# The first modulation formed by feature block, with the first two projection units run block by block behind it

## The diff under test

The weights of the first two parts of the modulation are laid out by feature block: one load of 1 MB brings, for block b, all eight pieces of the 128 shift columns and the 128 scale columns. VectorE sums six of the eight pieces of a block (256 wide), and TensorE adds the other two pieces and sums over partitions. The modulation, `h_hi` and `h_lo` of a block are formed while the next blocks are summed, and TensorE runs the six matmuls of units 0 and 1 for a block when its `h_lo` is there. Units 0 and 1 have weight slots of their own (`sx_hi`, `sx_lo`), so units 2 and 3 are split into `w_hi` and `w_lo` without a wait for them. x is loaded in four pieces, its row statistics and scaling come before the sums on VectorE, and the square-root function is called once early on ScalarE. `hf` moves from VectorE to ScalarE. The clear of the accumulator is GpSimd's first work. Unit 1 no longer stands between unit 0 and the turn of dt.

```diff
+ON_PE = 2
...
+        def weights(slot):
+            return w_hi[:, slot], w_lo[:, slot]
...   (loads)
-            sp.dma_start(x_tok[:], arrays["x"]).then_inc(x_in, 16)
-            for k in range(8):
-                sp.dma_start(ada0[:, k], arrays["ada"][k]).then_inc(ada0_in[k], 16)
-            for k in range(8):
-                sp.wait_ge(ada0_steps, k + 1)
-                sp.dma_start(ada0[:, k], arrays["ada"][8 + k]).then_inc(ada0_in[k], 16)
-            for u in range(4):
-                sp.dma_start(raw[:, u], arrays["stream"][u]).then_inc(raw_landed[u], 16)
+            for t in range(NT):
+                sp.dma_start(x_tok[:, t], arrays["x"][:, t]).then_inc(x_in[t], 16)
+            def load_first(b):
+                if b >= 4:
+                    sp.wait_ge(mod0_sums, b - 3)
+                sp.dma_start(ada0[:, b % 4], arrays["ada_first"][b]).then_inc(ada0_in[b % 4], 16)
+            def first_units(us):
+                for u in us:
+                    sp.dma_start(raw[:, u], arrays["stream"][u]).then_inc(raw_landed[u], 16)
+            first_units((0,))
+            load_first(0)
+            load_first(1)
+            first_units((1,))
+            for b in range(2, DB):
+                load_first(b)
+            first_units((2, 3))
...   (GpSimd)
-            pool.wait_ge(setup, 1)
-            split(0, 0, 0, 16)
-            split(1, 1, 1, 16)
-            pool.wait_ge(row_stats, 4)
-            pool.wait_ge(h_lo_ready, DB)
             nc.gpsimd.memset(ssd_acc[:], 0.0).then_inc(acc_cleared, 1)
-            for u in range(2, UNITS):
+            for u in range(4):
+                split(u, u, 16, *((sx_hi[:, u], sx_lo[:, u]) if u < 2 else weights(u % 2)))
+            for u in range(4, UNITS):
                 pool.wait_ge(units_done, 1 + u - 1)
-                split(u, u % 4, u % 2, 16 * (u // 4 + 1))
+                split(u, u % 4, 16 * (u // 4 + 1), *weights(u % 2))
...   (TensorE)
-            def mod_sum(m):
-                pe.wait_ge(ada0_steps, 8 * (m + 1))
-                for b in range(DB):
-                    mm = nc.tensor.matmul(ps[:, 2, 8 * m + b:8 * m + b + 1], acc0[:, m, b * P:(b + 1) * P],
-                                          ones[:, 0:1], start=True, stop=True)
-                mm.then_inc(mod0_sums, 1)
-            mod_sum(0)
             pe.wait_ge(row_scaled, 4)
             for b in range(DB):
...   (the transposes of x)
-            mod_sum(1)
-            unit(0, 0, 0, each=(h_lo_ready, 1, 1))
+            def mod_sum(b):
+                pe.wait_ge(ada0_in[b % 4], 16 * (b // 4 + 1))
+                pe.wait_ge(cact_ready, 1)
+                if b >= 2:
+                    pe.wait_ge(mod0_ready, 2 * b - 3)
+                for m in range(2):
+                    out, cols = ps[:, 2 - b % 2, 2 * b + m:2 * b + m + 1], slice(m * P, (m + 1) * P)
+                    for k in range(KT - ON_PE, KT):
+                        nc.tensor.matmul(out, ada0[:, b % 4, k, cols], small[:, k:k + 1], start=(k == KT - ON_PE),
+                                         stop=False, skip_group_check=True)
+                    if m == 0:
+                        pe.wait_ge(ada0_steps, (KT - ON_PE) * (b + 1))
+                    mm = nc.tensor.matmul(out, acc0[:, b % 2, cols], ones[:, 0:1], start=False, stop=True,
+                                          skip_group_check=True)
+                mm.then_inc(mod0_sums, 1)
+            def first_tiles(k):
+                pe.wait_ge(h_lo_ready, k + 1)
+                for u, bank in ((0, 0), (1, UNIT_BANKS[2])):
+                    if k == 0:
+                        pe.wait_ge(split_done, u + 1)
+                    w = slice(k * P, (k + 1) * P)
+                    nc.tensor.matmul(ps[:, bank], sx_hi[:, u, w], h_hi[:, k], start=(k == 0), stop=False,
+                                     skip_group_check=True)
+                    nc.tensor.matmul(ps[:, bank], sx_hi[:, u, w], h_lo[:, k], start=False, stop=False,
+                                     skip_group_check=True)
+                    mm = nc.tensor.matmul(ps[:, bank], sx_lo[:, u, w], h_hi[:, k], start=False, stop=(k == KT - 1),
+                                          skip_group_check=True)
+                    if k == KT - 1:
+                        mm.then_inc(units_done, 1)
+            for b in range(DB):
+                mod_sum(b)
+                if b >= 2:
+                    first_tiles(b - 2)
+            first_tiles(DB - 2)
+            first_tiles(DB - 1)
...
-                conv(0)
                 if first:
                     turn_dt()
+                else:
+                    conv(0)
                 conv(1)
...   (ScalarE)
+            act.wait_ge(setup, 3)
+            A(small[:, 20:21], eps[:, 0:1], ACT.Sqrt)
             for t in range(NT):
+                act.wait_ge(x_in[t], 16)
...
-            act.wait_ge(mod0_ready, 2)
             act.wait_ge(xn_ready, DB)
             for b in range(DB):
+                act.wait_ge(mod0_ready, 2 * b + 2)
+                if b >= 2:
+                    act.wait_ge(h_lo_ready, b - 1)
+                A(hf[:, b % 2], xn[:, b], ACT.Identity, bias=mod[:, b:b + 1], scale=coef[:, 0, b:b + 1])
                 A(h_hi[:, b], xn[:, b], ACT.Identity, bias=mod[:, b:b + 1],
                   scale=coef[:, 0, b:b + 1]).then_inc(h_hi_ready, 1)
...   (VectorE; ada_start(0), the row scaling and ada_start(1) stood in this order before)
+            def ada_start(b):
+                n = (KT - ON_PE) * b
+                dve.wait_ge(ada0_in[b % 4], 16 * (b // 4 + 1))
+                if b >= 2:
+                    dve.wait_ge(mod0_sums, b - 1)
+                for k in range(KT - ON_PE):
                     if k == 0:
+                        TS(acc0[:, b % 2], ada0[:, b % 4, k], small[:, k:k + 1], None, ALU.mult).then_inc(ada0_steps, 1)
                     else:
+                        dve.wait_ge(ada0_steps, n + k)
+                        STT(acc0[:, b % 2], ada0[:, b % 4, k], small[:, k:k + 1], acc0[:, b % 2], ALU.mult,
                             ALU.add).then_inc(ada0_steps, 1)
+            def take_first_mod(b):
+                by_part = "p (m b) -> p m b"
+                dve.wait_ge(mod0_sums, b + 1)
+                TT(mod[:, 0:16].rearrange(by_part, m=2)[:, :, b], ps[:, 2 - b % 2, 2 * b:2 * b + 2],
+                   col("ada_b", 0, 16).rearrange(by_part, m=2)[:, :, b], ALU.add).then_inc(mod0_ready, 1)
+                dve.wait_ge(mod0_ready, 2 * b + 1)
+                STT(coef[:, 0, b:b + 1], mod[:, 8 + b:9 + b], 1.0, col("g_pre", b, 1), ALU.add,
+                    ALU.mult).then_inc(mod0_ready, 1)
+            def first_lo(b):
+                dve.wait_ge(h_hi_ready, b + 1)
+                TT(h_lo[:, b], hf[:, b % 2], h_hi[:, b].bitcast(F32), ALU.subtract).then_inc(h_lo_ready, 1)
...   (reciprocal of the row norms, row scaling)
+            for b in range(DB + 2):
                 if b < DB:
+                    ada_start(b)
+                if 1 <= b <= DB:
+                    take_first_mod(b - 1)
+                if b >= 2:
+                    first_lo(b - 2)
```

More of the change, by code:

```diff
@@ L180, in build @@
         g = area(FREE + 32 * KB, FREE + 112 * KB)
+        xn = g("xn", [P, DB, S])
         x_tok = g("x_tok", [P, NT, D])
[L182 to L186, removed]
+        ada0 = g("ada0", [P, 4, KT, 2 * P])
+        acc0 = g("acc0", [P, 2, 2 * P])
+        junk = g("junk", [P, D])
+        hf = g("hf", [P, 2, S])
+        sx_hi = at("sx_hi", FREE + 112 * KB, [P, 2, UW], F32R)
+        sx_lo = at("sx_lo", FREE + 120 * KB, [P, 2, UW], F32R)
         g = area(FREE + 32 * KB, END)
@@ L256, in build @@
         tab_in = sem("tab_in")
-        x_in = sem("x_in")
-        ada0_in = [sem(f"ada0_in{i}") for i in range(8)]
+        x_in = [sem(f"x_in{i}") for i in range(NT)]
+        ada0_in = [sem(f"ada0_in{i}") for i in range(4)]
         setup = sem("setup")
@@ L268, in build @@
         xn_ready = sem("xn_ready")
-        hf_ready = sem("hf_ready")
         h_hi_ready = sem("h_hi_ready")
@@ L433, in load_ada @@
                 sp.wait_ge(ada_steps, 1 + 16 * a + max(n - 2, 0))
-                src = arrays["ada"][bass.ds(16 + 8 * a + n // 2, 1)].rearrange("m p w -> (m p) w")
+                src = arrays["ada"][bass.ds(8 * a + n // 2, 1)].rearrange("m p w -> (m p) w")
                 sp.dma_start(ada_raw[n % 3][:], src[:, n % 2 * S:(n % 2 + 1) * S]).then_inc(ada_in[n % 3], 16)
@@ L463, in _, with split @@
         def _(pool):
-            def split(u, raw_slot, slot, landed):
+            def split(u, raw_slot, landed, hi, lo):
                 pool.wait_ge(raw_landed[raw_slot], landed)
@@ L467, in split @@
                     w = slice(hv * S, (hv + 1) * S)
-                    ins = nc.gpsimd.tensor_scalar(w_hi[:, slot, w], raw[:, raw_slot, w], 1.0, 1.0, ALU.mult,
-                                                  ALU.mult).then_inc(split_hi, 1)
```

(41 more changed lines are left out.)

## The program it belongs to

```python
c_act = jax.nn.silu(c)
mod = c_act @ ada_w + ada_b                       # 1024 x 6144 weights
sh1, sc1, gt1, sh2, sc2, gt2 = jnp.split(mod, 6, axis=-1)
h = rmsnorm(x, mix_pre_g) * (1.0 + sc1) + sh1
proj = h @ w_in                                   # every column of w_in needs all of h
z, xbc, dt_raw, sc_b, sc_c, sc_h, gates = split(proj)
...                                               # convolutions, chunked scan, gates, FFN,
                                                  # then a Fourier and attention block
```

## Where the time went without the edit

| what | before |
|---|---|
| time, median of 3 runs | 1561.02 us (1560.79 to 1561.41) |
| profiled execution | 1561.39 us, span 1559.6 us |
| TensorE busy | 1504.3 us, 96% of the span |
| VectorE busy | 800.7 us, 51% |
| ScalarE busy | 542.0 us, 35% |
| GpSimd busy | 974.2 us, 62% |
| chain that ended last, TensorE's share | 92% |
| mean granted TensorE clock | 0.989 of full speed |

### Its profile

One profiled execution on the slowest core, in us unless ns is written; L12 is line 12 of the kernel. 1 busy time (PEld: TensorE's weight loads), 2 busy tenths in 40 slices (PEclk: granted clock), 3 DMA queues, 4 the chain that ended last, 5 costly groups with the idle time before them and its releaser, 6 DMA issues.

```text
span 1559.6 us, 21459 instructions
## 1 busy us (share of the span) xinstructions
PE 1504.3 (96%) x7486; PEld 1229.7 (79%) x7486; DVE 800.7 (51%) x964; ACT 542.0 (35%) x859; POOL 974.2 (62%) x949
## 2 busy tenths in 40 slices
PE   3899999999999999999899999999899999999998
PEld 3688888888888888877688888888678888888876
DVE  5647666576566557331645555400373573836534
ACT  3353461362263121111522222200343645545432
POOL 1565666665765778676577777766557554545442
PEclk9899999999999999999899999999899999999999
DMA  8243433533533334224132222322342221111231
GB/s 334 83 132 106 142 122 129 162 113 110 186 108 113 105 133 162 95 82 149 57 105 94 94 94 94 107 96 95 104 164 94 68 68 68 67 67 67 74 116 54
DMA packets 65610, 172.08 MB, mean 110 GB/s; under 512 B 5616, under 2 KB 22128, under 8 KB 64912
## 3 DMA queue, kind: packets, MB, share of 16 engines
q1 hardware_dynamic: 45792, 151.47, 28.3%
q10 hardware_dynamic: 19760, 19.86, 4.0%
HBM read 167.05 MB, written 4.26 MB: 110 GB/s over the span
## 4 chain that ended last, share of the span: by engine, by line
PE 92%; DVE 4%; issue 1%; POOL 1%; DMA 1%; ACT 0%; SPq 0%; DVEq 0%; POOLq 0%
PE ps L501 17%; PE ps L504 17%; PE ps L503 17%; PE ps L518 6%; PE ps L520 6%; PE ps L519 6%; PE ps L792 3%; PE ps L793 3%; PE ps L794 3%; PE ps L940 2%; PE ps L966 2%; PE ps L952 1%; DVE acc L1539 1%; PE ps L689 1%; DVE xr L1890 1%
## 5 line engine op out<-in xcount | busy, mean ns | idle before, releaser
L468 POOL TENSOR_SCALAR w_hi<-raw 128x512 fp32r<-128x512 f32 x472 | 324.0, 705 | 560.4 <-PE ps L504 266.4
L473 POOL TENSOR_TENSOR w_lo<-raw,w_hi 128x512 fp32r<-128x512 f32 x472 | 655.3, 1410 | 0.0
L501 PE MATMUL ps<-h_hi,w_hi 128*128 128x512 f32 x984 | 390.2, 397 | 5.4 <-DVE h_lo L1565 4.2
L504 PE MATMUL ps<-h_hi,w_lo 128*128 128x512 f32 x984 | 384.1, 390 | 0.0
L503 PE MATMUL ps<-h_lo,w_hi 128*128 128x512 f32 x984 | 383.8, 390 | 0.0
L501 PEld LDWEIGHTS ps<-h_hi,w_hi 128*128 128x128 f32 x984 | 185.2, 188 | 49.2 <-issue 8.4
L504 PEld LDWEIGHTS ps<-h_hi,w_lo 128*128 128x128 f32 x984 | 185.1, 188 | 39.1
L503 PEld LDWEIGHTS ps<-h_lo,w_hi 128*128 128x128 f32 x984 | 185.4, 188 | 38.7 <-issue 1.4
L518 PE MATMUL ps<-h_hi,w_hi 128*128 128x512 f32 x368 | 148.4, 403 | 0.4 <-POOL w_lo L473 0.4
L520 PE MATMUL ps<-h_hi,w_lo 128*128 128x512 f32 x368 | 143.7, 390 | 0.0
L519 PE MATMUL ps<-h_lo,w_hi 128*128 128x512 f32 x368 | 143.4, 390 | 0.0
(11 more groups left out here) (259 smaller groups left out, 2332.6 us busy)
## 6 DMA issues: line engine op xcount, KB each, us to landing
raw<-stream SPq DMA_DIRECT2D x236, 512.0 KB, 3.2
ada_raw<-ada SPq DMA_DIRECT2D x64, 256.0 KB, 3.5
ada<-ada SPq DMA_DIRECT2D x16, 512.0 KB, 9.1
abc<-acs_dram ACTq DMA_DIRECT2D x16, 512.0 KB, 6.5
x_tok<-x SPq DMA_DIRECT2D x1, 2048.0 KB, 8.1
xr<-x_classes ACTq DMA_DIRECT2D x1, 2048.0 KB, 10.2
x_dram<-xr ACTq DMA_DIRECT2D x1, 2048.0 KB, 10.8
x_res<-x_dram ACTq DMA_DIRECT2D x2, 1024.0 KB, 7.7
```

The costliest lines, as they stand in the source:

```text
L468: ins = nc.gpsimd.tensor_scalar(w_hi[:, slot, w], raw[:, raw_slot, w], 1.0, 1.0, ALU.mult, ALU.mult).then_inc(split_hi, 1)
L473: ins = nc.gpsimd.tensor_tensor(w_lo[:, slot, w], raw[:, raw_slot, w], w_hi[:, slot, w].bitcast(F32), ALU.subtract)
L501: nc.tensor.matmul(ps[:, bank], w_hi[:, slot, w], x_hi[:, k0 + k], start=start and k == 0, stop=False)
L504: mm = nc.tensor.matmul(ps[:, bank], w_lo[:, slot, w], x_hi[:, k0 + k], start=False, stop=stop and k == tiles - 1)
```

## A guess before measuring

Bound by TensorE behind the opening, so unit 2's start counts: first column sum by 24.5 us, six blocks 25, splits 3, last block off TensorE near 56, unit 2 about 57 instead of 58.52; 1559.5 us, range 1554.5 to 1565.

## Timing with the edit

The edit hardly moved the run time (+0.29%).

The changed kernel takes 1566.07 us (median of 7 runs, 1564.08 to 1567.62) against 1561.31 us (7 runs, 1560.79 to 1561.81): ratio 1.0029, 95% interval 1.0017 to 1.004, slower by about 4.8 us by the medians. The profiled execution took 1566.23 us, with a span of 1564.4 us against 1559.6. Its seven runs fall into two groups by the granted clock averaged over the run: four at 0.981 to 0.982 took 1566.07 to 1567.62 us, three at 0.988 took 1564.08 to 1565.49. The kernel before has no such split: its 44 runs beside the experiments lie at 0.988 to 0.991.

A forecast was written before the change was run, and what follows sets the result against it.

The forecast's parts named there:

- The place of the loss or gain: End of the opening: unit 2 would start its dense stream at about 57 us instead of 58.52, gaining about 1.5 us.
- the order of steps: Opening: scaling of x done by 15 to 16.5 us, transposes and copies 7 us later, then sums block by block.
- VectorE's own price: Block work on VectorE: multiply and five steps 3.0 us, modulation 0.45, low part 0.72, so 4.15 us a block.
- the low part: Last piece of VectorE's work on each block, forming `h_lo`: put at 0.72 us.
- The strongest way to the other side: Block work: TensorE at half clock, three blocks' tail ends 3.5 us later, 1564 us; only slower overall has a chance, 0.24.
- freed time: TensorE and DMA in the opening: the time the change frees there was said never to be the limit; no size.
- The tail: After VectorE's last block: the block leaves TensorE near 56 us, dt's turn awaits its evacuation, unit 2 starts at about 57.
- what GpSimd's splits cost VectorE: Block sums beside the splits of units 2 and 3: small VectorE steps stretch, 293 to 719 ns; 3 us charged.
- the row scaling: Early opening, moved ahead of all sums: done by 15 to 16.5 us, beside a GpSimd split.
- the first column sum: Start of TensorE's block sums, after the eight transposes and copies: by 24.5 us.

## Afterwards

### Why the prediction was wrong

**What was right.** The place of the loss or gain (the start of unit 2, the first unit that the change leaves alone), the order of steps, and VectorE's own price in the main: 3.73 us for an undisturbed block where 4.15 was forecast, the low part 684 ns as before. The strongest way to the other side, a half clock through the block work, is what happened in four of seven runs, with 1566.07 us measured against the 1564 named for it.

**The step that failed: TensorE had no term.** The forecast let VectorE pace the blocks at 4.15 us and said of TensorE that its freed time "was never the limit"; in its way to the other side it charged a half clock only to the tiles (matmuls of 128x512) of the last three blocks, 3.5 us. It had no term for the column sums, the one-column matmuls that add up a block over the partitions. Each block has six of them, which the trace shows as 12 records (entries of the profile) of about 0.21 us at half clock; with six tiles at 0.43 us a block takes TensorE 5.12 us, against VectorE's 3.73. From 29.6 to 62 us TensorE sets the chain alone, and unit 2 starts at 63.50 us instead of the forecast 57. With eight of the 12 records left out (two of the eight pieces missing from the sum) the work behind units 0 and 1 starts 3.0 us earlier and the kernel takes 1564.0 us.

**The tail was mis-sized too.** With those records left out VectorE's last step ended near 53.1 us, about the 53 that the forecast adds up to (24.5, 25 and 3 us), and unit 2 still started at 60.48 and not at 57. That 53 came out is in part luck: six blocks 0.42 us cheaper each made up for splits that cost 1.7 us more than the 3 charged. From there to unit 2 the forecast had 4 us; from the last column sum at 53.28 it took 7.2, most of it at half clock. In the kernel with all column sums and the splits of units 2 and 3 made to wait, in a run at full clock there, it took 6.7 us from the last column sum at 48.69 to unit 2 at 55.43, because the last block's scaling, rounding, low part (1.24 us, beside a split) and tiles follow one another. No run has the tail at full clock and without a split, so how short it can be stays open.

**The other mis-sized term: what GpSimd's splits cost VectorE.** The forecast charged 3 us. With eight of the 12 records left out, the two blocks beside the splits of units 2 and 3 took 12.19 us instead of 7.46, 4.7 us more, and the kernel was still slower than before (ratio 1.001, interval 1.0001 to 1.002). With these splits made to wait as well, unit 2 started at 54.63 instead of 60.48 us and the time fell from 1564.0 to 1558.8 us. A step with two tensor inputs went from 0.49 to as much as 1.39 us, close to the length of one GpSimd subtract (1.4 us on average). On this the Trainium skill's page "SBUF — State Buffer", section "Who interferes with whom", says that a VectorE instruction with two SBUF inputs contends with a GpSimd instruction that reads SBUF, and not with one that only writes it. The trace agrees in the first half; the second half no run here shows. Instructions with one tensor input stretched as well: a block's first step from 0.35 to 0.70 us, and the row scaling, forecast to end by 16.5 us, took 5.11 instead of 2.74 us beside the split of unit 0 and ended at 18.4. That cost little: the first column sum started at 24.27 us, where 24.5 was forecast, as soon as the transposes (18.53 to 24.43) left TensorE free and without a wait for their last copies.

**The main cause.** The changed kernel is slower because TensorE, at half clock, needs 5.12 us a block where VectorE needs 3.73; behind this limit stands a second one, VectorE beside GpSimd's splits, and either alone keeps the gain away. In runs where the clock stays down the first gives 1566 to 1568.7 us whether or not the splits wait. Where the clock rises early the second paces, and the changed kernel still takes 1564.1 to 1565.5 us. The table gives medians; its first two rows sort the runs of a kernel by their mean granted clock (0.981 to 0.983 against 0.988 to 0.991):

| | splits of units 2 and 3 early | splits wait for the last column sum |
|---|---|---|
| all column sums, clock stays low | 1566.7 us (4 runs) | 1566.9 us (4 runs) |
| all column sums, clock rises early | 1564.6 us (3 runs) | 1557.7 us (6 runs) |
| column sums cut to 4 records of 12 | 1564.0 us (10 runs) | 1558.8 us (10 runs) |

Traces stand behind the upper left cell, the middle right one and the lower two. For the middle left cell the trace is that of the changed kernel with 48 matmuls of filling ahead of the blocks, in a run of 1563.98 us at a mean clock of 0.988: there the chain stands on VectorE from 26 to 53.07 us with all 12 records a block. No run of the upper right cell was profiled; that TensorE sets it is argued from its clock and time. Only in the two lower cells on the right is the kernel before (1561.3 to 1561.9 us) beaten, and the bottom one leaves out two of eight pieces. The complete kernel with the waiting splits had six runs of ten at 1556.8 to 1560.2 us and four at 1566.1 to 1568.7, so it is no sure gain. The kernel before avoids both limits: its column sums stand apart from the tiles and number 32 records instead of 96, and its splits of units 2 and 3 run when VectorE has finished the sums.

**On the clock.** In the changed kernel's profile TensorE is busy 5.00 of 5.00 us in every stretch from 30 to 60 us, at a granted clock of 0.50, which is 1.2 of 2.4 GHz. The Trainium skill's page "TensorE: Matmul & The Clock Gate", section "What's actually happening", says that "the default state is throttled, and activity releases the throttle". If the profile's busy time were that activity, the clock would have been full here; the trace does not bear that out for this mix of one-column records and tiles.

**What stays open.** Why the clock rises near 40 us in one run and at 60.5 in another. With the splits made to wait it rose near 40 us, in the midst of the same mix of sums and tiles that left it low in the changed kernel. Up to there the two kernels run the same work at the same pace (blocks of column sums start at 34.40 and 39.52 us in the one, at 34.27 and 39.39 in the other, and GpSimd's split of unit 2 starts in the changed kernel only at 43.46), so the waiting splits are not what raised it. Filling added to TensorE (40 matmuls of 128x512 ahead of the transposes, one ahead of each of the eight blocks of transposes, then 2 to 4 a block) did not settle it: three of ten such runs stayed low, at 1576 to 1577.5 us.

### What to carry to other kernels

When work moves to an engine that looks idle, add up that engine's whole cycle, one-column f32 matmuls with it, at the lower of the two granted clocks, and compare it with the engine that is meant to pace: here 5.12 against 3.73 us a block. A split brought forward on GpSimd is not free while VectorE is the pace (here 4.7 us over two blocks); bring it forward only to where VectorE waits. When one limit is taken away and less comes back than it cost, look in the chain for the next limit behind it, and when the times of one kernel fall into groups, sort them by the granted clock before averaging.

### What the runs showed that was not expected

- TensorE stayed at half clock through 30 us without an idle record, on 12 records of one-column matmuls and six tiles (matmuls of 128x512) a block; in the changed kernel the clock rose near 60.5 us, when tiles alone had run since 56.96.
- A one-column f32 matmul shows as two records. It cost about 0.21 us a record at half clock and about 0.11 at full (24.27 to 25.53 us: 12 records in 1.26 us), so its price follows the clock although it streams one column.
- The granted clock reads 1.00 at the very start, but the work there does not bear it out: in the kernel before, 16 one-column records took 3.54 us at a clock shown as 1.00 (22 to 26 us) and 3.58 us at 0.50 (36 to 40 us). In the run with filling everywhere the first matmuls of 128x512 came six in 2 us (7 to 9 us) and later fifteen in 3 us (11 to 14 us), both at a clock shown as 1.00.
